# Pairing the gate projections and moving the modulation sums inside a two-layer mixer kernel

### What is the reference?

```python
mod = (silu(cond) @ ada_w + ada_b)              # 6 x 1024 values, for c and for c_ctx
sh_a, sc_a, gt_a, sh_m, sc_m, gt_m = split(mod, 6)
h = x * (1 + sc_a) + sh_a
aq, ak, av, ag, lr_f, lr_b, bz, cq, ck, cv, mg = split_cols(h @ w_in)
o = gla(aq, ak, av, decay(lr_f)) + reversed gla(..., decay(lr_b))
br_a = o * rsqrt(mean(o*o) + eps) * norm_g * silu(ag)           # per head
br_b = u * (w_s @ layer_norm(v) + b_s)         # u, v = split(gelu(bz))
br_c = window_attention(rope(cq), rope(ck), cv, k_ctx, v_ctx, sink)
y = sum_n sigmoid(mg_n) * (br_n @ w_branch_n) @ w_out
x = layer_norm(alpha * x + gt_a * y)
x = layer_norm(alpha * x + gt_m * moe(x * (1 + sc_m) + sh_m))
```

### Which lines change?

The ring has five buffers, and the sixth buffer's place holds the sums of the modulation blocks that layer 0 makes early. Those are the eight blocks for layer 1: their sums and products now stand among the input projections of layer 0, not at the end of its merge. The other sixteen blocks go beside merge steps 4 to 19. Gates are made two at a time, and branch projections follow in the next unit. Head gating goes to units 0 and 2 (from 2 and 5), and the rotations go to units 0 and 2, three in each (from units 0, 1 and 2, two in each). The merge order of the branches changes so that branch C comes last for both halves.

```diff
-RING = 6
+RING = 5
+HOME_PARTS = 6
...
 def rot_beside(u):
-    return (2 * u, 2 * u + 1) if u < 3 else ()
+    return {0: (0, 1, 2), 2: (3, 4, 5)}.get(u, ())
...
 def heads_beside(u):
-    return {2: (0, 1), 5: (2, 3)}.get(u, ())
+    return {0: (0, 1), 2: (2, 3)}.get(u, ())
...
+def mod_beside(m):
+    return MOD_FIRST + m - MOD_FROM if MOD_FROM <= m < MOD_FROM + MOD_ALL - MOD_FIRST else None
+def mods_early(l, after):
+    if l == DEPTH - 1:
+        return ()
+    return {("ak", 0): (0,), ("ak", 1): (1,), ("tok", 0): (2,), ("tok", 1): (3,), ("tok", 2): (4,), ("tok", 3): (5,), ("u", 1): (6, 7)}.get(after, ())
...
 # the table of results, attention stage
         for h in heads_beside(u):
             job("A", "ms", h)
-        if gate_beside(u) is not None:
-            gate(gate_beside(u))
         for c in rot_beside(u):
             job("D", "rot", c)
-        if branch_beside(u) is not None:
-            branch(branch_beside(u))
         if u:
             job("D", "pv", u - 1)
+        if gates_beside(u) is not None:
+            gates(gates_beside(u))
+        for m in branches_beside(u):
+            branch(m)
         for i in (2 * u, 2 * u + 1):
             job("A", "pT", i)
...
 # VectorE, input projections
+                if l < DEPTH - 1:
+                    conditioned(2, first_acc)
                 for c in range(4):
...
+                    if l < DEPTH - 1:
+                        conditioned(3 + c, first_acc)
+                    dve.wait_ge(on.softplus, 3 * c + 3)
                     tt(mg3[:, c, :], aqk[:, c % 2, :], bufA, ALU.mult)
                     tt(mg3[:, 4 + c, :], aqk[:, 2 + c % 2, :], bufM, ALU.mult).then_inc(on.qk_ready, 1)
-
+                    early(("tok", c))
+
+                if l < DEPTH - 1:
+                    conditioned(7, first_acc)
                 on.wait_moved(dve, ("vtok", 1, T - 1))
...
                 tt(vtok, vtok, bc(lnb.unsqueeze(1), [P, T, 512]), ALU.add).then_inc(on.vn_ready, 1)
                 dve.wait_ge(on.vn_ready, 1)
+                early(("u", 1))
```

More of the change, by code:

```diff
@@ L44 @@
 LANE = P // 2
-MERGE_LATE = 16
 def late_projections(p, t):
@@ L58, in rot_beside, with gates_beside, branches_beside @@
 def rot_beside(u):
-    return (2 * u, 2 * u + 1) if u < 3 else ()
+    return {0: (0, 1, 2), 2: (3, 4, 5)}.get(u, ())
 def merge_step(m):
-    n, r = divmod(m, 8)
-    return r // 4, (1, 0, 2)[n], r % 4
-def gate_beside(u):
+    run, q = divmod(m, 4)
+    half, n = ((0, 1), (0, 0), (1, 1), (1, 0), (0, 2), (1, 2))[run]
+    return half, n, q
+def gates_beside(u):
     if u < 12:
[L70 to L77, removed]
+        return u if u % 2 == 0 else None
+    return {13: 12, 16: 14, 19: 16}.get(u)
+def branches_beside(u):
+    if u < 11:
+        return (u - 1, u) if u % 2 else ()
+    return {11: (10,), 12: (11,), 14: (12,), 15: (13,), 17: (14,), 18: (15,)}.get(u, ())
+MERGE_LATE = 16
 def heads_beside(u):
-    return {2: (0, 1), 5: (2, 3)}.get(u, ())
+    return {0: (0, 1), 2: (2, 3)}.get(u, ())
 def key_tiles(n):
@@ L96, with sum_count @@
 STAGED = GROUP + 1
-def modulated(l, m):
-    return m < MERGE_LATE or l < DEPTH - 1
+MOD_FROM = 4
+def mod_beside(m):
[4 more added lines that the diff above has]
+    return {("ak", 0): (0,), ("ak", 1): (1,), ("tok", 0): (2,), ("tok", 1): (3,), ("tok", 2): (4,), ("tok", 3): (5,), ("u", 1): (6, 7)}.get(after, ())
+def sum_count(l, b):
+    return b + 1 if l < DEPTH - 1 else b - MOD_FIRST + 1
 def by_scalar(t, h):
@@ L140, in build_tables, with early @@
     block(("win", C_AQ, 256), ("aq", 1))
+    def early(after):
+        for b in mods_early(l, after):
+            block(("ada", b), ("mod", b))
+            job("D", "mod", b)
+    block(("win", C_AK, 256), ("ak", 1))
     for c in range(2):
         job("D", "ak", c)
-    block(("win", C_AK, 256), ("ak", 1))
+        early(("ak", c))
     for c in range(4):
@@ L153, in build_tables @@
             job("A", "u", c)
-            if c % 2:
-                block(("win", C_U + 128 * (c - 1), 256), ("u", c))
+            early(("u", c))
+            if c % 2 == 0:
+                block(("win", C_U + 128 * c, 256), ("u", c + 1))
         if c:
@@ L175, in build_tables, with gates @@
                 job("A", "o", p, t - 1)
-    def gate(m):
+    def gates(m):
         half, n, q = merge_step(m)
[L179 to L184, removed]
+        block(("mg", half, n, q // 2), ("gate", half, n, q + 1))
+        for i in (m, m + 1):
+            if mod_beside(i) is not None:
+                block(("ada", mod_beside(i)), ("mod", mod_beside(i)))
+        block(("wb", half, n, q // 2), ("proj", half, n, q + 1))
         job("A", "gate", half, n, q)
+        job("A", "gate", half, n, q + 1)
     def branch(m):
         job("D", "proj", *merge_step(m))
-        if modulated(l, m):
+        if mod_beside(m) is not None:
             job("D", "mod", mod_beside(m))
@@ L196, in build_tables @@
             job("A", "ms", h)
-        if gate_beside(u) is not None:
-            gate(gate_beside(u))
         for c in rot_beside(u):
             job("D", "rot", c)
-        if branch_beside(u) is not None:
-            branch(branch_beside(u))
         if u:
             job("D", "pv", u - 1)
+        if gates_beside(u) is not None:
+            gates(gates_beside(u))
+        for m in branches_beside(u):
+            branch(m)
         for i in (2 * u, 2 * u + 1):
             job("A", "pT", i)
[L207 to L210, removed]
+    job("D", "pv", UNITS // 2 - 1)
+    branch(MERGE_LATE)
+    branch(MERGE_LATE + 1)
+    for m in range(MERGE_LATE + 2, MERGE_STEPS, 2):
+        gates(m)
         branch(m)
+        branch(m + 1)
     for t in range(T + 1):
@@ L319, in build_program @@
         const = sb("const", CONST_W)
-        store = sb("store", RING * BLK + KD * TOK + 12 * TOK)
+        store = sb("store", HOME_PARTS * BLK + KD * TOK + 12 * TOK)
         ring = store[:, 0:RING * BLK]
-        hT = store[:, RING * BLK:RING * BLK + KD * TOK]
-        br = store[:, RING * BLK + KD * TOK:RING * BLK + KD * TOK + 12 * TOK]
+        beside = store[:, RING * BLK:HOME_PARTS * BLK]
+        hT = store[:, HOME_PARTS * BLK:HOME_PARTS * BLK + KD * TOK]
+        br = store[:, HOME_PARTS * BLK + KD * TOK:HOME_PARTS * BLK + KD * TOK + 12 * TOK]
         mg = sb("mg", KD * TOK)
@@ L383, in build_program @@
         gtmp = lr
+        first_acc = [beside[:, 512 * i:512 * (i + 1)] for i in range(2)]
         bcA = ar[:, 0:4096].rearrange("p (v d) -> p v d", v=4)
@@ L448, in __init__ @@
                 self.landed = [sem(f"landed{i}") for i in range(RING)]
+                self.landed_beside = sem("landed_beside")
                 self.vectors_in, self.gates_in, self.mixer_in, self.router_in = (sem(n) for n in ("vectors_in", "gates_in", "mixer_in", "router_in"))
                 self.acc_ready = sem("acc_ready")
-                self.softplus, self.decay_ready, self.exp_ready, self.qk_ready = (
-                    sem(n) for n in ("softplus", "decay_ready", "exp_ready", "qk_ready"))
+                self.softplus, self.decay_ready, self.qk_ready = (
+                    sem(n) for n in ("softplus", "decay_ready", "qk_ready"))
                 self.var_ready, self.std_ready, self.vn_ready = sem("var_ready"), sem("std_ready"), sem("vn_ready")
@@ L500, in moe_slot, with expert_in @@
             def moe_slot(self, s, part):
-                return (self.moe_block + 3 * s + part) % RING
+                return self.expert_in((3 * s + part) % HOME_PARTS)[0]
+            def expert_in(self, i):
+                if i == RING:
+                    return self.landed_beside, 0
+                n = (self.moe_block + i) % RING
+                return self.landed[n], len(range(n, self.moe_block, RING))
             def wait_block(self, pe, name, more=0):
                 n = self.block_no[name]
+                if n >= self.moe_block:
+                    n -= self.moe_block
+                    landed, before = self.expert_in(n % HOME_PARTS)
+                    pe.wait_ge(landed, 16 * (before + n // HOME_PARTS + 1) + more)
+                    return None
                 pe.wait_ge(self.landed[n % RING], 16 * (n // RING + 1) + more)
@@ L538, in __call__, with row_sums @@
                 self.eng.wait_ge(self.semaphore, self.n)
-        def row_sums(step, block, sums):
+        def row_sums(step, block, sums, ks=range(KD)):
             w = block.rearrange("p (k c) -> p k c", k=KD)
-            for k in range(KD):
+            for k in ks:
                 for c in range(2):
@@ L549, in row_sums @@
                         last = nc.vector.scalar_tensor_tensor(out=out, in0=w[:, k, :], scalar=scalar, in1=out, op0=ALU.mult, op1=ALU.add)
-                if k < KD - 1:
+                if k < ks[-1]:
                     step(last)
@@ L837, in _ @@
                         on.wait_filled(sp, on.blocks[n - RING][1])
-                    if l == 0 and n == 3:
+                    if l == 0 and n == 4:
```

(108 more changed lines are left out.)

9 lines of the change are left out of this document (1 added, 8 removed).

### Where does the old version spend its time?

How to read it: one execution, slowest core, us unless ns; L and a number is a source line. 1 busy time by engine, 2 the same in 40 slices (tenths; PEclk the granted TensorE clock), 3 DMA queues, 4 the chain that set the end, 5 groups by cost and what they waited for, 6 DMA issues and landing times.

```text
span 2100.0 us, 25029 instructions
## 1 busy us (share of the span) xinstructions
PE 2010.4 (96%) x9957; PEld 1348.4 (64%) x9957; DVE 964.4 (46%) x2068; ACT 486.3 (23%) x778; POOL 140.3 (7%) x198
## 2 busy tenths in 40 slices
PE   6999999999999998999889999999999999999995
PEld 3787776677767786333457877766677677853333
DVE  1136118667766776111172350286677316651116
ACT  1241103433420001111143411134334200101112
POOL 2000000000010003000030000000000000020001
PEclk8999999999999999999999999999999999989998
DMA  9691112324243515998671111124232422369994
GB/s 371 217 333 48 33 51 72 126 90 141 74 163 128 211 54 206 357 365 331 250 267 60 61 50 32 50 73 143 82 133 72 170 81 100 119 229 355 368 341 171
DMA packets 169509, 345.31 MB, mean 164 GB/s; under 512 B 10865, under 2 KB 124081, under 8 KB 159729
## 3 DMA queue, kind: packets, MB, share of 16 engines
q1 hardware_dynamic: 141712, 248.97, 33.5%
q0 software_dynamic: 21024, 72.00, 9.3%
q10 hardware_dynamic: 6656, 22.71, 2.7%
HBM read 286.17 MB, written 60.10 MB: 165 GB/s over the span
## 4 chain that ended last, share of the span: by engine, by line
PE 83%; DMA 8%; DVE 6%; ACT 1%; issue 1%; POOL 1%; SPq 0%; POOLq 0%; DVEq 0%; ACTq 0%
PE PS L1044 78%; DMA store<-in_expert_w_up_dram 4%; PE PS L1048 4%; DMA ar<-in_ada_w_dram 1%; DVE ar L1725 1%; DMA mg<-rows_h,idxi 1%; DMA xr<-out_y_dram 1%; DVE xr L549 1%; ACT store L1514 0%; POOL rows L1016 0%; DMA mg<-rows,posi 0%; DVE store L1725 0%; ACT ar L1514 0%; DMA store<-rows,posi 0%; PE PS L558 0%
## 5 line engine op out<-in xcount | busy, mean ns | idle before, releaser
L1044 PE MATMUL PS<-store 128*128 128x320 f32 (+2 forms) x4192 | 1102.0, 424 | 2.6 <-DVE ar L1725 1.7
L1044 PEld LDWEIGHTS PS<-store 128*128 128x128 f32 (+1 forms) x4192 | 780.7, 189 | 297.1 <-issue 19.1
L1044 PE MATMUL PS<-store,mg 128*64 (+2 forms) x2152 | 499.1, 536 | 22.1 <-DMA store<-in_expert_w_up_dram 12.3
L1044 PEld LDWEIGHTS PS<-store,mg 128*64 128x64 f32 (+1 forms) x2152 | 233.6, 155 | 236.7 <-issue 211.9
L549 DVE SCALAR_TENSOR_TENSOR xr<-store,cs,xr 128x256 f32<-128x256 f32 x560 | 246.7, 482 | 10.0
L1514 ACT ACTIVATE xr<-PS 128x256 f32<-128x256 f32 (+1 forms) x108 | 56.1, 525 | 554.8 <-PE PS L1044 554.8
L1514 ACT ACTIVATE ar<-PS 128x640 f32<-128x640 f32 (+4 forms) x131 | 86.8, 694 | 373.1 <-PE PS L1048 188.9
L1725 DVE TENSOR_TENSOR mg<-PS,mg 128x256 f32<-128x256 f32 x33 | 14.0, 425 | 317.4 <-ACT mg L1514 317.4
L1514 ACT ACT_TABLE_LOAD x112 | 143.7, 1283 | 2.0
L1725 DVE TENSOR_TENSOR ar<-PS,xr 128x640 f32<-128x640 f32 x32 | 26.4, 825 | 153.2 <-PE PS L1044 153.2
L1514 ACT ACTIVATE mg<-PS 128x256 f32<-128x256 f32 x66 | 25.4, 384 | 241.6 <-PE PS L1044 223.3
(11 more groups left out here) (249 smaller groups left out, 1408.1 us busy)
## 6 DMA issues: line engine op xcount, KB each, us to landing
store<-in_w_in_dram SPq DMA_DIRECT2D x50, 1024.0 KB, 7.3
store<-in_ada_w_dram SPq DMA_DIRECT2D x43, 1024.0 KB, 5.0
store<-in_expert_w_gate_dram SPq DMA_DIRECT2D x33, 1024.0 KB, 8.5
store<-in_expert_w_up_dram SPq DMA_DIRECT2D x33, 1024.0 KB, 10.8
store<-in_expert_w_down_dram SPq DMA_DIRECT2D x33, 1024.0 KB, 5.6
rows<-const POOLq DMA_DIRECT2D x2, 8960.0 KB, 36.4
rows<-ar ACTq DMA_DIRECT2D x33, 512.0 KB, 8.9
mg<-rows SPq DMA_DIRECT2D x27, 512.0 KB, 11.9
```

The source lines that it names most:

```text
L1044: return nc.tensor.matmul(out, lhsT, rhs, start=start, stop=stop, skip_group_check=True)
```

### How long did it take before?

| | before |
|---|---|
| three executions, us | 2101.12, 2103.98, 2105.12 |
| median, us | 2103.98 |
| profiled execution, span, us | 2100.0 |
| mean granted TensorE clock | 0.982 |
| TensorE matmul busy | 2010.4 us, 96% |
| VectorE busy | 964.4 us, 46% |
| ScalarE busy | 486.3 us, 23% |
| DMA, mean | 164 GB/s |

### What was expected?

The prediction took TensorE, busy 96% of the span, to bound the kernel. It summed 2104 + 6.5 + 15 - 5 to about 2120 us and predicted 2119 us, range 2104 to 2131.

### Faster or slower?

New time over old: 1.0271, so slower.

| | before | after |
|---|---|---|
| median of four executions, us | 2104.55 | 2161.15 |
| ratio, 95% interval | | 1.0271 [1.0253, 1.0289] |
| profiled execution, span, us | 2100.0 | 2160.6 |
| mean granted TensorE clock | 0.982 | 0.976 |
| TensorE matmul busy, us | 2010.4 | 2023.8 |

The kernel became 2.7% slower, some 57 us. The last three lines are read from the timelines of TensorE. The projections of layer 0 took on about 7 us of modulation products that left the merge, so layer 0 lost some 17 us in the projections and 22 us in attention and merge, and layer 1 lost 21 us in attention and merge. These make up the 60.6 us by which the two profiled executions differ.

The account below looks back on a forecast made before the run.

Parts of the forecast that it names:

- TensorE would wait rather than save work: Whole kernel: no product is removed, only moved, and the new order makes TensorE wait in two places; slower: 0.79.
- all three terms of the sum: Added to 2104 us: 6.5 us at the third u projection, 15 us in units 0 and 2, minus 5 us of old waits.
- Waits of 3 to 5 us in each of units 0 and 2: Attention, both layers: the third rotation waits for ScalarE's slot, unit 2's gate for VectorE's head gating; some 15 us in all.
- The wait of 6.5 us at the third u projection: Layer 0 projections: TensorE waits about 6.5 us for block 6's PSUM slot, held until the layer norm of v ends.
- The sum of block 7: Layer 0: block 7's sums stand on VectorE ahead of the layer norm of v and take 7.7 us.
- About 5 us of old waits go: Against the new waits, about 5 us of TensorE's waits in the kernel before were to vanish.

### Why the forecast had the direction and not the size

The main cause of the 57 us is that TensorE, which is busy 94 to 96% of the span, runs into PSUM slots that VectorE or ScalarE has not yet freed. Only four slots rotate, so a result four places back in the list must have been moved. The attention order makes the larger part: with the old order of attention and merge put back alone, the kernel took 2123.2 us against 2161.15 (38.0 us less). The eight early modulation blocks make most of the rest: with these alone put back, it took 2144.6 us (16.5 us less). The two together account for 54.5 us. They were not put back in one run, but the traces show them in separate stretches: with the blocks back the projections of layer 0 end at 312.41 us (313.05 before, 336.83 after), and with the old order back attention and merge take 397.1 and 396.7 us in the two layers (402.6 and 396.5 before, 417.9 in both after). The remaining 2 us are no more than the spread of the runs. The ring of five stands in both of these kernels, so no cost of it shows; it was not tried by itself.

**Right: TensorE would wait rather than save work.** The forecast was 2119 us, slower, in a range that ended at 2131. No product was removed, and the waits named in units 0 and 2 and at the third u projection all came. The size failed in all three terms of the sum, which missed some 41 us together: by the differences of runs below, 10 us at the early blocks, 9 us in units 0 and 2, 19 us at the old waits, and 2 to 3 us that no run places.

**Waits of 3 to 5 us in each of units 0 and 2, some 15 us over both layers: the waits were right, their price was not.** They measured 4.78 and 4.97 us in layer 0, 4.79 and 3.91 us in layer 1, 18.45 us in all. But with rotations and head squares spread over units 0 to 4, so that these waits vanish, the kernel took 2136.8 us, 24.4 us less. The further 6 us are what the sum had no term for: behind the waits of 2.40 and 2.57 us the granted TensorE clock was 0.50, and the next two gates took 20.04 us and not 17.49. (In the two profiled executions attention and merge differ by 28 us, 18.45 us of it these waits and the rest longer products behind them.)

**The wait of 6.5 us at the third u projection, as the only cost of the early blocks: right place, wrong sum.** That wait was 4.06 us, with a projection of 11.22 us behind it that takes 8.78 us at the full clock; that both together come to 6.5 us is luck. The forecast put the cost of the other early blocks, which stand in the stages ahead, at nothing, and gave no reason; whether their weights would be there in time it did not ask. They were not: the weights of block 3 landed late, VectorE stood idle for 12.25 us, the move that frees TensorE's slot stood queued behind that block's sum, and TensorE waited 8.26 us more. With the zeroing of the expert rows moved away from this stretch the kernel took 2152.4 us, 8.8 us less, and the weights of block 3 landed 16.5 us after issue, not 26.8 us, those of block 4 5.1 us, not 24.4 us. The sum of block 7 was priced in VectorE's time (7.7 us, and it took 6.9); what cost more was the time of the DMA engines.

**"About 5 us of old waits go": wrong in sign, and the largest miss.** In the kernel before, all waits of TensorE in attention and merge come to 6.4 us over both layers, so there was hardly that much to gain. The kernel with the spread units and the pairs took 2136.8 us, the one with the whole old order 2123.2 us; these 13.6 us are the price of the pairs and what else belongs to the new order. In the traces some 12 us of it are waits, of 0.5 to 0.9 us at many changes of unit: with gates in pairs there is no gate in every second unit, so the scores of a new unit come right behind a branch projection, a modulation block or a gate whose result VectorE or ScalarE has yet to move. Which part of the new order (the pairs, the merge order or the place of the blocks) makes how much of it was not tried one by one.

**Moving the gates does not cure it.** With the pair of gates put between head squares and rotations in units 0 and 2, the kernel took 2160.5 us: the old waits went, but waits of 3.04 and 3.40 us came at the next scores, for VectorE's rotations. What helped was to have less in one unit, not another order in it.

### What carries over to other kernels?

When the busiest engine writes into a few rotating slots, go through the list at the distance of the rotation: for each result, what must have moved the one that many places back, and how much work lies between. Work that is short for the writer and long for its readers, such as squares and rotations, should stand alone between long products, spread over the list. Work put into another engine's idle time must also be checked for when its data lands, and a wait of some microseconds is charged with the slow clock behind it.

### What was not expected of the hardware?

The price of a wait in clock: behind waits of 8.26 us, of 4.06 us, of 2.40 and 2.57 us close together, and of 3.04 us, matmuls ran at a granted clock of 0.50 (1.2 GHz), and the work right behind took about 2.5 us longer (11.22 against 8.78 behind 4.06 us, 20.04 against 17.49 behind 2.57 us, 11.30 against 8.88 behind 3.04 us). Behind a wait of 1.03 us the clock was 1.00. The Trainium skill, in "TensorE: Matmul & The Clock Gate", section "What's actually happening", says that the throttled state is the default and activity releases it; these stretches agree: behind the wait that ended at 388.70 us the granted clock was 0.50, and from 392 to 404 us, with products running on, 0.92.

Beside a transfer of 9 MB on one queue, a 1 MB load on another took 24.4 us from issue to landing, and 5.1 us with that transfer moved away; the load issued just ahead of the transfer took 26.8 and 16.5 us.

Between an exponential and a logarithm ScalarE loaded a table each way, 1.28 us at 341.03 and at 343.96, and with two of these the chain on which the third rotation waits is 2.6 us longer. The Trainium skill, in "ScalarE: Activation LUTs", section "Table sets: the hidden batching unit", says that one set holds both functions, so that one load would do; in this program, which asks for no table load itself, the trace shows one for each.
